# Down-projection rows of the experts in neighbouring pairs, and transposes over every second column

## What was changed

A down unit holds 256 rows of an expert's down weights. Before, partition p held rows p and p + 128 of the unit, two runs of 4 KB; now it holds rows 2p and 2p + 1, one run of 8 KB. To match, the transposes of a chunk take, for each half of 256 columns, first the even and then the odd columns of `hid`, so that the moving operand is read with a step of two floats. The bytes loaded, the products and their order stay; within a half the inner index is summed in another grouping.

```diff
-            dn = moe_dn.rearrange("(m p) n -> p m n", p=P)
+            dn = moe_dn.rearrange("(m p t) n -> p m (t n)", p=P, t=2)
...
                     if kind == "d":
-                        src = dn[:, bass.ds(e * (DFE // P) + j * 4 + 2 * n, 2), :]
+                        src = dn[:, bass.ds(e * (DFE // (2 * P)) + j * 2 + n, 1), :]
...
                 psx = slot_group(x, it)
+                rows_of_unit = hid[:, i % 2, :].rearrange("p (q n t) -> p q n t", q=2, t=2)
                 for k in range(4):
-                    mm = pe.transpose(psx[:, k * P:(k + 1) * P], hid[:, i % 2, k * P:(k + 1) * P], ident)
+                    mm = pe.transpose(psx[:, k * P:(k + 1) * P], rows_of_unit[:, k // 2, k % 2, :], ident)
```

More of the change, by code:

```diff
@@ L1143, in turn_hidden @@
                 psx = slot_group(x, it)
+                rows_of_unit = hid[:, i % 2, :].rearrange("p (q n t) -> p q t n", q=2, t=2)
                 for k in range(4):
-                    mm = pe.transpose(psx[:, k * P:(k + 1) * P], hid[:, i % 2, k * P:(k + 1) * P], ident)
+                    mm = pe.transpose(psx[:, k * P:(k + 1) * P], rows_of_unit[:, k // 2, k % 2, :], ident)
                 mm.then_inc(x_full, 1)
```

## The program it belongs to

```python
def swiglu(h, w_gate_up, w_down):
    gate, up = jnp.split(h @ w_gate_up, 2, axis=-1)
    return (jax.nn.silu(gate) * up) @ w_down

def moe_swiglu(h, router, w_gate_up, w_down):
    ...
    for e in range(N_EXPERTS):
        out = out + combine[:, e:e + 1] * swiglu(hf, w_gate_up[e], w_down[e])
```

## The kernel as it stood

| what | before |
|---|---|
| median of three executions | 1633.03 us |
| the profiled execution: its time, its span | 1633.78 us, 1632.0 us |
| PE, DVE, ACT busy over the span | 97%, 83%, 59% |
| chain that ended last: PE, DVE, issue, DMA | 84%, 10%, 3%, 2% |
| loads of the experts' down weights | 112 of 1024 KB, 7.2 us from issue to landing |
| loads of the experts' gate and up weights | 224 of 1024 KB, 6.9 us from issue to landing |
| DMA packets over the span | 168705, of which 168137 under 8 KB |
| granted TensorE clock, mean | 0.992 |

### One profiled run, no edit

How to read it: one execution, slowest core, us unless ns; L and a number is a source line. 1 busy time by engine, 2 the same in 40 slices (tenths; PEclk the granted TensorE clock), 3 DMA queues, 4 the chain that set the end, 5 groups by cost and what they waited for, 6 DMA issues and landing times.

```text
span 1632.0 us, 24278 instructions
## 1 busy us (share of the span) xinstructions
PE 1587.1 (97%) x9080; PEld 1350.4 (83%) x9080; DVE 1350.7 (83%) x1302; ACT 964.7 (59%) x856; POOL 159.2 (10%) x151
## 2 busy tenths in 40 slices
PE   7999999999999999999999999999999999999996
PEld 5889789999889978788888888888888888888885
DVE  8876856655678778898998998998998998998998
ACT  3334444434645436677677677676777767767763
POOL 5000039950300000000000000000000000000000
PEclk9999999999999999999999999999999999999998
DMA  7433855554434567999999999999999999999993
GB/s 251 155 104 130 288 194 182 187 195 133 130 109 141 196 254 282 349 367 349 348 364 341 347 375 337 348 374 343 351 369 339 353 373 336 341 375 347 353 366 112
DMA packets 168705, 456.44 MB, mean 280 GB/s; under 512 B 7927, under 2 KB 60184, under 8 KB 168137
## 3 DMA queue, kind: packets, MB, share of 16 engines
q1 hardware_dynamic: 167880, 450.91, 77.2%
q0 software_dynamic: 768, 4.75, 0.8%
HBM read 453.01 MB, written 2.62 MB: 279 GB/s over the span
## 4 chain that ended last, share of the span: by engine, by line
PE 84%; DVE 10%; issue 3%; DMA 2%; ACT 1%; DVEq 0%; SPq 0%; ACTq 0%
PE psum L694 20%; PE psum L696 19%; PE psum L695 19%; PE psum L701 5%; PE psum L789 5%; PE psum L702 5%; PE psum L703 5%; DVE wl L451 3%; PE psum L762 2%; PE psum L1145 1%; DMA ring<-in_w_out 1%; PE psum L814 1%; DVE hid L2074 1%; DVE ring_split L451 1%; DVE xa L2135 1%
## 5 line engine op out<-in xcount | busy, mean ns | idle before, releaser
L451 DVE TENSOR_TENSOR wl<-ring,wh 128x2048 fp32r<-128x2048 f32 x269 | 608.7, 2289 | 78.3 <-ACT wh L445 72.6
L445 ACT ACTIVATE wh<-ring 128x2048 fp32r<-128x2048 f32 x307 | 580.6, 1919 | 116.1 <-PE psum L696 68.6
L695 PE MATMUL psum<-wl,xgh 128*128 128x512 f32 x896 | 349.0, 390 | 0.0
L694 PE MATMUL psum<-wh,xgh 128*128 128x512 f32 x704 | 281.7, 400 | 0.5 <-DVE wl L451 0.5
L696 PE MATMUL psum<-wh,xgl 128*128 128x512 f32 x704 | 274.9, 391 | 0.0
L695 PEld LDWEIGHTS psum<-wl,xgh 128*128 128x128 f32 x896 | 168.6, 188 | 32.3
L694 PE MATMUL psum<-wh,hidh 128*128 128x512 f32 x440 | 173.5, 394 | 3.4 <-DVE wl L451 3.4
L695 PE MATMUL psum<-wl,hidh 128*128 128x512 f32 x448 | 174.4, 389 | 0.0
L696 PE MATMUL psum<-wh,hidl 128*128 128x512 f32 x440 | 171.5, 390 | 0.0
L451 DVE TENSOR_TENSOR wl<-ring,wh_spare 128x2048 fp32r<-128x2048 f32 x72 | 164.7, 2288 | 7.9 <-ACT wh_spare L445 7.6
L694 PEld LDWEIGHTS psum<-wh,xgh 128*128 128x128 f32 x704 | 132.2, 188 | 32.4 <-DVE wl L451 7.2
(11 more groups left out here) (398 smaller groups left out, 2711.9 us busy)
## 6 DMA issues: line engine op xcount, KB each, us to landing
ring<-in_moe_gu SPq DMA_DIRECT2D x224, 1024.0 KB, 6.9
ring<-in_moe_dn SPq DMA_DIRECT2D x112, 1024.0 KB, 7.2
ring<-in_w_in SPq DMA_DIRECT2D x26, 1024.0 KB, 5.3
ring<-in_w_gu SPq DMA_DIRECT2D x22, 1024.0 KB, 5.1
ring<-in_w_dn SPq DMA_DIRECT2D x11, 1024.0 KB, 4.9
ring<-in_w_out SPq DMA_DIRECT2D x8, 1024.0 KB, 6.6
ring<-in_w_pg SPq DMA_DIRECT2D x8, 1024.0 KB, 5.0
ring<-in_w_ba SPq DMA_DIRECT2D x4, 1024.0 KB, 5.1
```

What stands on the lines that cost most here:

```text
L445: eng.activation(parts(u)[0], ring[:, ring_slot(u), :], ACT.Copy).then_inc(hi_ready, 1)
L451: eng.tensor_tensor(lo, ring[:, ring_slot(u), :], hi.bitcast(F32), ALU.subtract).then_inc(lo_ready, 1)
L694: pe.matmul(dst, ah, bh, start=first, stop=False, skip_group_check=True)
L695: pe.matmul(dst, ah, bl, start=False, stop=False, skip_group_check=True)
```

## Forecast, written ahead of the run

The prediction took TensorE to bound the experts' stage, busy 896.12 of 900 us. It counted 0 us for the down loads and a free step in the transposes, summing to 0 us: 1633.0 us, range 1630 to 1640.

## Measured

Change in run time: +0.14%.

The kernel after the change takes 1634.76 us (median of 22 runs, 1633.11 to 1640.4); the kernel before, timed beside it, 1632.76 us (median of 22, 1630.89 to 1636.87). The ratio is 1.0014, 95% interval 1.0008 to 1.0021: slower by 2.0 us. It is a small step: single executions of the two kernels overlap, but the interval leaves out 1. The profiled execution took 1636.13 us with a span of 1634.3 us.

The account below looks back on a forecast made before the run.

Parts of the forecast that it names:

- TensorE sets the time in the experts' stage: Experts' stage: TensorE is busy 896.12 of 900 us, and no row from 700 to 1600 us names a load ending a wait.
- a down load which lands earlier is worth 0 us: The 112 down loads, 7.2 us each: landing a microsecond sooner starts no consumer earlier, counted as 0 us.
- the transposes lie on the path: A chunk's four transposes: 0.43 us together, 0.108 us each, with no gap to the matmul before.
- reading every second float is free: Transposes: a step of two passes over 9.5 bytes per ns, about the 512-column matmuls' 8.9, so expected free.
- at worst the step halves the pace of the moving operand: Transposes: 0.43 us more for each of 56 chunks, 24 us, so 1657 us; slower in all had chance 0.18.
- The sum of 0 us: Whole kernel: 0 us for the down loads and a free step in the transposes, giving 1633.0 us.
- the same: Whole kernel: outcome of an unchanged time, chance 0.75, against 0.07 for faster and 0.18 for slower.
- the first of two theories: Step-of-four transposes: load paced by span, beyond 207 ns; up to 0.5 us more per chunk, 1637 to 1662 us.

## Review

### Why the time rose by two microseconds, and which step of the prediction failed

The main cause is the weight load of the experts' transposes. With its 128 columns taken at a step of two floats it lasts 207 ns at the median in place of 139. Most of the 68 ns stays hidden, but about 35 ns per chunk of four transposes do not, and TensorE has no slack to take them in: 56 chunks make 2.0 us. The kernel went from 1632.76 to 1634.76 us, ratio 1.0014 (1.0008 to 1.0021). With the new down loads alone it was at 1.0001 (0.9991 to 1.0012) and its weight loads at 139 ns; with the new transposes alone at 1.0020 (1.0009 to 1.0031) and 203 ns.

The steps of the prediction, one by one:

- That TensorE sets the time in the experts' stage, and that nothing waits for the loads from memory: held. TensorE is busy 896.50 of 900 us after the change, and with the loads alone changed the time stays.
- That a down load which lands earlier is worth 0 us: held. It lands in 7.0 us in place of 7.2 with half its packets, and a pass of the kernel with only this half of the change takes 124.42 us against 124.47.
- That the transposes lie on the path: held. Their delay shows in the chain, 0.43 to 0.47 us for four.
- That reading every second float is free: this is the step that failed. It compared the pace of the transposes with that of the 512-column matmuls, as if `hid` streamed past. But `hid` is the operand that is loaded, and the row to ask about was the weight load's, 139 ns for transposes that start every 108 ns. The cost of a step in that load was put at nothing without a row for it; it was 35 ns per chunk, 2.0 us in all. Which operand is loaded could be seen before: the names in the trace stand as moving operand first, stationary second (`psum<-wh,xgh` for a product whose stationary operand is `xgh`), and so `psum<-cst,hid` says that `hid` is loaded.
- That at worst the step halves the pace of the moving operand, at 24 us: the direction was this one, the operand and the size were not. 0.035 us per chunk were lost and not 0.43.
- The sum of 0 us was therefore 2.0 us short. The time lies in the range of 1630 to 1640 us, and "the same" had the largest chance, 0.75; but the range is five times as wide as the move, so this says nothing for the step that failed. A move of 0.14% that is clear of the measurement was forecast as none.

The distances between starts show how the 35 ns come about (means over 56 chunks, in ns, worked out from the traces of the kernel before, the kernel after, and a run of the kernel after whose transposes take every fourth column in place of every second):

| from start to start | before | after | step of four |
|---|---|---|---|
| matmul ahead to first transpose | 234 | 242 | 235 |
| first to second | 109 | 110 | 110 |
| second to third | 108 | 118 | 121 |
| third to fourth | 109 | 120 | 120 |
| fourth to next matmul | 46 | 55 | 55 |
| next matmul to the one behind it | 318 | 315 | 317 |
| all, with one matmul more | 1155 | 1191 | 1190 |

The means of the fifth row hold a few long waits; its medians are 28, 39 and 40 ns.

All four loads of a chunk became longer, but not all of them cost time. By their place in the chunk their medians went from 139, 139, 141 and 140 ns to 196, 196, 208 and 209. The second load grew by 57 ns and the distance behind the first transpose stayed: only the first chunk, where TensorE had sat idle before, differs there (165 ns before, 222 after). The third and fourth stretch the distance by 10 and 11 ns. So it is not enough that a load is longer than the distance between two transposes; most of the cost appears, in these rows, where such loads follow each other closely. The second load starts 238 ns behind the first, the third 108 ns behind the second and the fourth 118 ns behind the third.

That the load sets the 118 to 120 ns is inferred, with this behind it: in all three traces the second, third and fourth load start 2 ns after the start of the transpose before them; from such a load's start to that of its own transpose it was 107 ns each before, is 107, 117 and 118 ns after the change and 107, 119 and 118 ns at a step of four; and the load is the only instruction of the group whose reading changed. Why 68 ns of load turn into 10 ns of distance, and why a step of four costs no more than one of two, is left open; no run here tells it.

The Trainium skill bears on both halves of the mistake. Its page "TensorE: Matmul & The Clock Gate" says under "What a matmul computes" that the left operand is the stationary one, loaded by an instruction of its own, and under "Part 4: PE-mode transpose" that a transpose is `out = in.T @ identity`. By that the data are loaded and the identity moves; the trace agrees, since a step in the data lengthened the load from 139 to 207 ns. The page "SBUF — State Buffer" says in a note under "Door 1: The DMA port swizzle" that SBUF has lines of 16 bytes, that consecutive accesses to one line get full bandwidth if there are two or more, and that for fp32 one can stride by 4 elements for free. By the two hits a step of two floats would be free and a step of four would not, and by the stride of 4 both would be. The runs differ from either reading: both steps lengthen the load, to 207 and to 210 ns, and both cost about 35 ns per chunk. The measurement decides.

### What to carry to other kernels

A layout that makes a load from memory tidier has to be paid for where the other operand is rearranged. Here no engine waited for that load, and the rearranging fell on the engine that sets the time, so there was nothing to win and 2.0 us to lose; look at the waits first. Before pricing a strided operand of TensorE, find out whether it is the moving or the loaded one, and take the weight load's row for the loaded one. The change in a load's recorded length is not yet its cost: compare the distances between the matmuls' starts, one by one.

### What the runs showed of the hardware

- A weight load of 128 float32 columns took 139 ns from neighbouring floats, 203 to 207 ns at a step of two and 210 ns at a step of four (medians). The prediction had a step of two as free, and the first of two theories had a step of four cost more than one of two.
- Of these 64 to 71 ns the second of four transposes in a row showed nothing in its distance, the third and fourth 10 to 13 ns each. The first, whose load runs under a 512-column matmul, showed 8 ns at a step of two and 1 ns at a step of four.
- Loads of 1 MB with runs of 8 KB per partition landed in 6.9 to 7.0 us, those with runs of 4 KB in 7.1 to 7.2 us: with the DMA engines about 95% busy in the stage, half the packets made hardly any difference.
